# A norm's per-token factor applied after the gate and up products instead of before them, on eight cores

## The diff under test

The gain norm2_g is put on x2 with ScalarE as each block of the output projection is done, so that the gate and up products no longer wait for the norm's per-token factor `inv`; VectorE multiplies the gate product by `inv` (z), the silu by `inv` once more (sz), and the up product by that. The squares of seven blocks are added on VectorE, and TensorE sums only two terms for each norm. The root's table is loaded ahead of the down tiles by a small activation. Of the last scaling, five blocks stay on VectorE with stores from SyncE, and three are weighted by ScalarE, multiplied by `inv` on GpSimd and stored from ScalarE's queue.

```diff
+ON_DVE = 5
...
+        zz = sb("zz_n", [P, 2, OWN])
         sg = sb("sg_n", [P, 2, OWN])
+        sz = sb("sz_n", [P, 2, OWN])
+        warm = sb("warm_n", [P, 1])
...
         @block.sync
-            for k in range(KD):
+            for k in range(ON_DVE):
                 sp.wait_ge(y_scaled, k + 1)
                 sp.dma_start(d["yT"][k * P:(k + 1) * P, :], y[:, k]).then_inc(y_stored, 16)
...
         @block.gpsimd
+            pool.wait_ge(inverted, 2)
+            for k in range(ON_DVE, KD):
+                pool.wait_ge(y_weighted, k - ON_DVE + 1)
+                pool.tensor_tensor(y[:, k], y[:, k], inv[:, 1], ALU.mult).then_inc(y_scaled_pool, 1)
...
         @block.scalar
                 if i >= KD:
-                    act.wait_ge(h_lo, KD)
+                    act.wait_ge(totaled, 1)
                 act.activation(sq[:, k], (x2 if i < KD else y)[:, k], ACT.Square).then_inc(squared, 1)
...
+            act.wait_ge(c_in, 32)
             for t in range(KD):
                 high_w(t + SPLIT)
+                act.wait_ge(added, t + 1)
+                act.activation(h2[:, HI, t], x2[:, t], ACT.Copy, scale=g2[:, t:t + 1]).then_inc(h_hi, 1)
                 square(t)
             root(0)
-            for k in range(KD):
-                act.wait_ge(scaled, k + 1)
-                act.activation(h2[:, HI, k], sq[:, k], ACT.Copy).then_inc(h_hi, 1)
             for n in range(NF):
-                act.wait_ge(tile_done, gate_tile(n) + 1)
+                act.wait_ge(z_made, n + 1)
                 if n >= 2:
                     act.wait_ge(silu, n - 1)
-                act.activation(sg[:, n % 2], bank(gate_tile(n)), ACT.Sigmoid).then_inc(sig, 1)
+                act.activation(sg[:, n % 2], zz[:, n % 2], ACT.Sigmoid).then_inc(sig, 1)
                 high_w(gate_tile(n) + SPLIT)
...
+            act.activation(warm[:], eps[:], ACT.Sqrt)
             for n in range(KD):
...
                 square(KD + n)
+                if n >= ON_DVE:
+                    act.wait_ge(squared, KD + n + 1)
+                    act.activation(y[:, n], y[:, n], ACT.Copy, scale=gf[:, n:n + 1]).then_inc(y_weighted, 1)
             root(1)
+            for k in range(ON_DVE, KD):
+                act.wait_ge(y_scaled_pool, k - ON_DVE + 1)
+                act.dma_start(d["yT"][k * P:(k + 1) * P, :], y[:, k]).then_inc(y_stored, 16)

         @block.vector
+            def sum_squares(i, k):
+
+                dve.wait_ge(squared, KD * i + k + 1)
+                if k > 1:
+                    dve.wait_ge(sq_sum, (KD - 2) * i + k - 1)
+                dve.tensor_tensor(sq[:, 0], sq[:, 0], sq[:, k], ALU.add).then_inc(sq_sum, 1)
+
+            def low_h(k):
+                dve.wait_ge(h_hi, k + 1)
+                dve.scalar_tensor_tensor(out=h2[:, LO, k], in0=x2[:, k], scalar=g2[:, k:k + 1], in1=h2[:, HI, k].bitcast(F32),
+                                         op0=ALU.mult, op1=ALU.subtract).then_inc(h_lo, 1)
...
             for t in range(KD):
                 low_w(t + SPLIT)
                 dve.wait_ge(tile_done, t + 1)
                 dve.tensor_tensor(x2[:, t], bank(t), x2[:, t], ALU.add).then_inc(added, 1)
-            invert(0)
-            for k in range(KD):
-                scale(k, 0, x2, g2, sq).then_inc(scaled, 1)
...
+                if t:
+                    low_h(t - 1)
+                if t > 1:
+                    sum_squares(0, t - 1)
+            low_h(KD - 1)
             for n in range(NF):
-                dve.wait_ge(sig, n + 1)
-                dve.tensor_tensor(sg[:, n % 2], bank(gate_tile(n)), sg[:, n % 2], ALU.mult).then_inc(silu, 1)
+                dve.wait_ge(tile_done, gate_tile(n) + 1)
+                if n == 0:
+                    invert(0)
+                dve.tensor_tensor(zz[:, n % 2], bank(gate_tile(n)), inv[:, 0], ALU.mult).then_inc(z_made, 1)
                 if n:
                     low_a(n - 1)
+                dve.wait_ge(sig, n + 1)
+                dve.wait_ge(z_made, n + 1)
+                dve.tensor_tensor(zz[:, n % 2], zz[:, n % 2], sg[:, n % 2], ALU.mult).then_inc(silu, 1)
+                dve.wait_ge(silu, n + 1)
+                dve.tensor_tensor(sz[:, n % 2], zz[:, n % 2], inv[:, 0], ALU.mult).then_inc(silu_scaled, 1)
                 low_w(gate_tile(n) + 1 + SPLIT)
                 dve.wait_ge(tile_done, gate_tile(n) + 2)
-                dve.wait_ge(silu, n + 1)
-                dve.tensor_tensor(act_in[:, n % 2], bank(gate_tile(n) + 1), sg[:, n % 2], ALU.mult).then_inc(a_made, 1)
+                dve.wait_ge(silu_scaled, n + 1)
+                dve.tensor_tensor(act_in[:, n % 2], bank(gate_tile(n) + 1), sz[:, n % 2], ALU.mult).then_inc(a_made, 1)
             low_a(NF - 1)
             for n in range(KD):
                 low_w(down_tile(n, 1) + SPLIT)
+                if n > 1:
+                    sum_squares(1, n - 1)
...
             invert(1)
-            for k in range(KD):
-                scale(k, 1, y, gf, y).then_inc(y_scaled, 1)
+            for k in range(ON_DVE):
+                dve.scalar_tensor_tensor(out=y[:, k], in0=y[:, k], scalar=gf[:, k:k + 1], in1=inv[:, 1],
+                                         op0=ALU.mult, op1=ALU.mult).then_inc(y_scaled, 1)

         @block.tensor
-                    pe.wait_ge(a_made if up else silu, f + 1)
+                    pe.wait_ge(a_made if up else z_made, f + 1)
...
+            def total(i, last):
+
+                if last:
+                    pe.wait_ge(squared, KD * (i + 1))
+                    pe.matmul(ps[:, FBANKS + i, 0:OWN], ones[:], sq[:, KD - 1], start=False, stop=True).then_inc(totaled, 1)
+                else:
+                    pe.wait_ge(sq_sum, (KD - 2) * (i + 1))
+                    pe.matmul(ps[:, FBANKS + i, 0:OWN], ones[:], sq[:, 0], start=True, stop=False)
+
+            for t in range(N_GATE + 1):
                 product(t)
-                if t:
-                    total(0, t - 1)
-            total(0, KD - 1)
-            for t in range(N_GATE, NTILE):
+            total(0, False)
+            total(0, True)
+            for t in range(N_GATE + 1, NTILE - 1):
                 product(t)
-                if t >= down_tile(1, 1) and TILES[t][2] == 1:
-                    total(1, TILES[t][1] - 1)
-            total(1, KD - 1)
+            total(1, False)
+            product(NTILE - 1)
+            total(1, True)
```

More of the change, by code:

```diff
@@ L1606, in merge_and_ffn @@
             sem("m_hi"), sem("m_lo"), sem("added"), sem("squared_n"), sem("totaled_n"), sem("rooted_n"), sem("inverted_n"))
-        scaled, h_hi, h_lo = sem("scaled_n"), sem("h_hi_n"), sem("h_lo_n")
-        sig, silu, a_made, a_hi, a_lo = sem("sig_n"), sem("silu"), sem("a_made"), sem("a_hi"), sem("a_lo")
-        y_added, y_scaled, y_stored = sem("y_added"), sem("y_scaled"), d["y_stored"]
+        h_hi, h_lo, sq_sum = sem("h_hi_n"), sem("h_lo_n"), sem("sq_sum")
+        z_made, sig, silu, silu_scaled, a_made, a_hi, a_lo = (
+            sem("z_made"), sem("sig_n"), sem("silu"), sem("silu_scaled"), sem("a_made"), sem("a_hi"), sem("a_lo"))
+        y_added, y_weighted, y_scaled, y_scaled_pool, y_stored = (
+            sem("y_added"), sem("y_weighted"), sem("y_scaled"), sem("y_scaled_pool"), d["y_stored"])
         block = ctx.enter_context(nc.Block())
@@ L1725, in low_w @@
                     subtract_high(dve, t).then_inc(w_lo_odd, 1)
-            def scale(k, i, src, g, out):
-                return dve.scalar_tensor_tensor(out=out[:, k], in0=src[:, k], scalar=g[:, k:k + 1], in1=inv[:, i], op0=ALU.mult, op1=ALU.mult)
+            def sum_squares(i, k):
[7 more added lines that the diff above has]
+                                         op0=ALU.mult, op1=ALU.subtract).then_inc(h_lo, 1)
             def invert(i):
@@ L1744, in _ @@
             dve.wait_ge(x_in, 32)
+            dve.wait_ge(c_in, 32)
             for t in range(KD):
@@ L1748, in _ @@
                 dve.tensor_tensor(x2[:, t], bank(t), x2[:, t], ALU.add).then_inc(added, 1)
-            dve.wait_ge(c_in, 32)
-            invert(0)
-            for k in range(KD):
-                scale(k, 0, x2, g2, sq).then_inc(scaled, 1)
[L1753 to L1757, removed]
+                if t:
[3 more added lines that the diff above has]
+            low_h(KD - 1)
             for n in range(NF):
-                dve.wait_ge(sig, n + 1)
-                dve.tensor_tensor(sg[:, n % 2], bank(gate_tile(n)), sg[:, n % 2], ALU.mult).then_inc(silu, 1)
+                dve.wait_ge(tile_done, gate_tile(n) + 1)
+                if n == 0:
+                    invert(0)
+                dve.tensor_tensor(zz[:, n % 2], bank(gate_tile(n)), inv[:, 0], ALU.mult).then_inc(z_made, 1)
                 if n:
                     low_a(n - 1)
+                dve.wait_ge(sig, n + 1)
[3 more added lines that the diff above has]
+                dve.tensor_tensor(sz[:, n % 2], zz[:, n % 2], inv[:, 0], ALU.mult).then_inc(silu_scaled, 1)
                 low_w(gate_tile(n) + 1 + SPLIT)
```

(4 more changed lines are left out.)

## The computation

```python
x = x + mix @ w_out                                # mix: both attention groups' outputs
h = x * rsqrt(mean(x * x) + EPS) * norm2_g         # second norm
x = x + (silu(h @ w_gate) * (h @ w_up)) @ w_down   # D_FF = 2816
y = x * rsqrt(mean(x * x) + EPS) * final_norm_g    # last norm
```

## The kernel as it stood

| | us |
|---|---|
| Time, median of 3 runs (lowest, highest) | 1150.14 (1147.01, 1152.41) |
| Time of the profiled execution | 1147.8 |
| Span of its slowest core (core 3) | 1146.3 |
| TensorE busy in the span | 922.5 |
| Pause from the last output-projection product to the first gate tile's end | 927.27 to 941.28 |
| One sum of squares on TensorE between down tiles | 0.44 |

### Profiler output for the unedited kernel

The page is one execution under the profiler, slowest core; times in us unless marked ns, Lnnn a source line. Parts: engine busy times, 40 slices in busy tenths (PEclk is TensorE's granted clock), DMA queues, the critical chain, the costliest instruction groups (busy, mean ns, idle before and its releaser), DMA issues. The chain is left out here.

```text
span 1146.3 us, 18130 instructions; the slowest of 8 cores (1132.6 to 1146.3 us)
## 1 busy us (share of the span) xinstructions
PE 922.5 (80%) x6354; PEld 825.4 (72%) x6354; DVE 516.1 (45%) x872; ACT 346.1 (30%) x578; POOL 247.4 (22%) x122
## 2 busy tenths in 40 slices
PE   0545699999998999921498799888894679999995
PEld 0545699889888999920165577666684669999995
DVE  3846696113443121116466443444413447777522
ACT  2423443232321000002133433333321444444431
POOL 1524333110001000024122212222000314443440
PEclk9876899999999999975668787787655789999998
DMA  7443534331313111159947632830002825556611
GB/s 203 129 115 105 168 134 141 116 125 45 117 62 95 43 47 44 47 130 149 300 129 202 171 82 80 257 80 19 19 1 66 291 91 183 184 180 204 221 61 38
DMA packets 105175, 139.66 MB, mean 122 GB/s; under 512 B 10216, under 2 KB 89464, under 8 KB 101432
## 3 DMA queue, kind: packets, MB, share of 16 engines
q1 hardware_dynamic: 88464, 127.84, 37.8%
q10 hardware_dynamic: 16624, 10.67, 3.5%
HBM read 109.13 MB, written 29.35 MB: 121 GB/s over the span
## 5 line engine op out<-in xcount | busy, mean ns | idle before, releaser
L641 PE MATMUL ps_project<-wsp,hT_hi 128*128 128x256 f32 (+1 forms) x1088 | 196.4, 283 | 0.0
L641 PEld LDWEIGHTS ps_project<-wsp,hT_hi 128*128 128x128 f32 (+1 forms) x1088 | 164.8, 184 | 6.6 <-issue 6.1
L641 PE MATMUL ps_project<-hT_hi,wsp 128*128 128x416 f32 (+1 forms) x560 | 153.8, 354 | 0.0
L641 PE MATMUL ps_project<-wsp,hT_lo 128*128 128x256 f32 (+1 forms) x544 | 152.9, 281 | 0.0
L1808 PE MATMUL ps_ffn<-h,wsp_n 128*128 128x260 f32 x1056 | 130.2, 286 | 4.4 <-DVE h L1755 4.2
L1808 PEld LDWEIGHTS ps_ffn<-h,wsp_n 128*128 128x128 f32 x1056 | 129.6, 190 | 5.6 <-issue 5.5
L1633 POOL TENSOR_TENSOR wsp_n<-wraw_n,wsp_n 128x1024 fp32r<-128x1024 f32 (+1 forms) x34 | 87.8, 2583 | 144.4 <-ACT wsp_n L1676 144.4
L982 POOL TENSOR_TENSOR kx<-kx,kr 128x1024 f32<-128x1024 f32 (+1 forms) x27 | 61.8, 2294 | 223.7 <-ACT kx L1035 223.7
L641 PEld LDWEIGHTS ps_project<-hT_hi,wsp 128*128 128x128 f32 (+1 forms) x560 | 99.7, 178 | 7.2
L641 PEld LDWEIGHTS ps_project<-wsp,hT_lo 128*128 128x128 f32 (+1 forms) x544 | 101.0, 186 | 0.2
L641 PE MATMUL ps_project<-hT_lo,wsp 128*128 128x416 f32 (+1 forms) x280 | 98.5, 352 | 0.0
(11 more groups left out here) (190 smaller groups left out, 1484.4 us busy)
## 6 DMA issues: line engine op xcount, KB each, us to landing
wraw<-in_w_in SPq DMA_DIRECT2D x25, 512.0 KB, 5.4
wraw_n<-in_w_gate SPq DMA_DIRECT2D x22, 512.0 KB, 4.2
wraw_n<-in_w_up SPq DMA_DIRECT2D x22, 512.0 KB, 4.6
wraw_n<-in_w_down SPq DMA_DIRECT2D x16, 704.0 KB, 5.6
xT<-in_x_all ACTq DMA_DIRECT2D x13, 640.0 KB, 5.5
cache<-in_cache_k SPq DMA_DIRECT2D x8, 1024.0 KB, 12.0
cache<-in_cache_v SPq DMA_DIRECT2D x8, 1024.0 KB, 6.4
out_new_kT<-late SPq DMA_DIRECT2D x20, 208.0 KB, 2.9
```

The source lines that it names most:

```text
L641: last = pe.matmul(out, lhs, rhs, start=k == 0 and m == 0, stop=k == KD - 1 and m == 2)
```

## Forecast, written ahead of the run

TensorE was taken to set the pace before, and a closed loop of about 7.0 us per gate/up pair after. 23 us lost against 15 gained gave 1158 us, range 1141 to 1168.

## Timing with the edit

Change in run time: +1.6%.

The changed kernel's time over that of the kernel before is 1.0159, 95% interval [1.0089, 1.0228]. The median of four runs was 1189.99 us (1171.08 to 1209.17); in two of the four one half of the chip was disturbed, and the ratio rests on the other two, 1171.08 and 1172.62 us. The profiled execution took 1172.62 us; its slowest core, core 7, spans 1171.0 us.

A forecast was written before the change was run, and what follows sets the result against it.

The forecast's parts named there:

- The loop of about 7.0 us, and 23 us lost in the gate and up tiles: Gate and up tiles: chained waits take about 7.0 us a pair against TensorE's 5.8; 20 pairs each lose about 1.15 us.
- A gain of 6.7 us in the pause of the second norm: Between output projection and first gate tile: TensorE's wait shrinks from 14.0 to an estimated 7.3 us.
- 3.7 us from taking six pairs of summing matmuls out of the out tiles: Output projection: six pairs of summing matmuls removed from TensorE give back about 3.7 us.
- 2.6 us gained in the down tiles, from six sums that leave TensorE: Down tiles: six summing matmuls of 0.44 us each removed from TensorE give back 2.6 us.
- 1.8 us at the end: Kernel's end: the Sqrt table load gives back 1.28 us and sharing the last scaling about 0.5.
- The sum: Whole change: 23 us lost in the gate and up tiles against about 15 us gained elsewhere; 8 us more was forecast.
- The way to the other side: Gate and up tiles: loop doesn't close or weight ring absorbs the lag; nearly all gains stay, about 1136 us; faster: chance 0.2.

## Review

### Why the prediction was wrong in its size, and right in its cause

**Main cause.** The change makes the gate and up tiles go at the pace of a closed chain of 7.00 us a pair, where TensorE needs 5.80. ScalarE's sigmoid now waits for z, the gate product times the norm's factor, on VectorE. ScalarE's weight split, and GpSimd's behind it, therefore start late. VectorE's low part of `a` ends only with GpSimd's split (2.39 us instead of 0.43), silu and its scaling stand behind it in order, and the next z behind those. The low part was held as long before the change (2.41 us), at no cost, since the sigmoid then waited for TensorE alone. Three runs show it. With the low part moved behind silu and its scaling, and nothing else changed, a pair took 6.15 us and the kernel was as fast as before (ratio 0.9981). With the even weight splits moved from GpSimd to VectorE, the low part took 0.43 us and a pair 6.17, although VectorE had 1.2 us more work. With the sigmoid taken straight from the gate product, which leaves the norm's factor out of it, and VectorE's instructions unchanged, a pair took 5.80 us and the kernel's ratio to the one before was 0.9845. So it is the loop, and not the amount of VectorE's work.

**The verdict.** 1158 us was forecast, in a range of 1141 to 1168; the runs on which the ratio of 1.0159 [1.0089, 1.0228] rests took 1171 and 1173 us. The direction was right and the size was not. Step by step, in the last stage:

- *The loop of about 7.0 us, and 23 us lost in the gate and up tiles:* held. Twenty rounds of 7.0 us stand in the trace of the slowest core, and from its first up tile to its first down product it is 149.0 us, where the kernel before took 1066.4 - 941.3 = 125.1. That is 23.9 us more. It includes a stop of 2.43 us for GpSimd's split of the first down tile's weights, which the sum did not have.
- *A gain of 6.7 us in the pause of the second norm:* held. From the last out product's end to the first up tile it took 14.0 us, and now 7.9 on the slowest core and 5.7 on core 3. The forecast did not count the clock: it was granted at 0.63 in that stretch before, and at 0.86 and 1.00 now. How much of the gain is due to it was not measured.
- *3.7 us from taking six pairs of summing matmuls out of the out tiles:* held, 29.7 to 25.9 us.
- *2.6 us gained in the down tiles, from six sums that leave TensorE:* this step failed. They took 4.1 us more, 65.9 to 70.0. The prediction did not follow the lag of the loop past the last gate tile. The second down tile needs the last 11 of the 22 blocks of `a`, and TensorE stops for 1.19 and 3.19 us for the low parts of the last two. The loop is slowest at its end, where GpSimd splits the larger weight tiles of the down product in 3.2 us instead of 2.4: the last round, from z to z, takes 8.81 us. Behind the stops the granted clock fell, to 0.93 to 0.98 over the down tiles against 1.00 before. What that costs is an estimate from the kernel with the low part moved: there the down tiles took 66.8 to 67.0 us on the cores that kept a clock of 1.00 and 68.3 to 68.5 on those at 0.98, about 1.5 us. Stops of 4.4 and clock of 1.5, less 2.1 for the sums, make 3.8 of the 4.1 us. Where the loop was open (the sigmoid from the gate product) TensorE made none of these stops, the clock stayed at 1.00 and the down tiles took 63.8 us: the gain of the sums was real, 2.1 us, and the lag hid it.
- *1.8 us at the end:* about right, 13.9 to 12.4. The Sqrt table's 1.28 us accounts for most of it. Sharing the scaling of the last norm, put down for 0.5, shortened no scaling: VectorE's five took 3.51 us beside GpSimd's three products, after 3.29 us for all eight.
- *The sum:* 8 us more was forecast and the stage took 14.7 more (248.8 to 263.5, medians of the cores). The down tiles alone are a miss of 6.7 us.

About 3.6 us are left between the stage's 14.7 and the ratio's 18.3 (0.0159 x 1150). The interval of the ratio holds both. In the profiled execution the slowest core began the stage at 906.9 us, where the cores began between 882.6 and 906.9; before, between 883.9 and 898.6. The start lies before anything that was changed, and with the low part of `a` moved, one core began at 906.7 too. Whether the change has any part in that spread was not tried, so the cause of this remainder stays open.

**The way to the other side** that the prediction named, a loop that doesn't close, with 1136 us, is what the kernel with the sigmoid from the gate product made: 1137.24 us. The gains of the other parts of the change are there, 248.8 - 233.0 = 15.8 us of the stage, and the closed loop, with its lag in the down tiles, spends 30.5.

**On the port.** In this kernel VectorE's `a` (two SBUF operands) took 2.39 us beside GpSimd's split and 0.43 without it. The Trainium skill, on the page "SBUF — State Buffer", in its section on the two separate sides of SBUF, says of the ports which VectorE and GpSimd share: "The shared pair is an **exclusive lock**, not a bandwidth split". The trace agrees: the low part ended 0.28 us after the split that had started before it (1007.69 + 2.39 against 1007.42 + 2.38).

### What to carry to other kernels

Before products are added to an engine that is less than half busy (VectorE was busy 45% of the span), write down the loop: which instruction releases which, in each engine's order, until the first one comes round again, and compare that sum, the waits for a port included, with the pace of the engine that should set the time. In each round, put work that can be held by another engine behind the steps of the chain that do not need it; here moving it behind two products was worth 0.85 us a pair. And follow a lag past the end of its loop, to the first consumer that needs the last results.

### What the runs showed of the hardware that was not expected

Dividing elementwise work between VectorE and GpSimd gave no speed where both read two SBUF operands: five scalings of 128x260 took 3.51 us on VectorE, 0.70 each, while GpSimd made three products in 2.73 us; alone, VectorE took 0.41 each (3.29 / 8). The Trainium skill, "Perfetto Trace Analysis", section "Optimizing Scalar/DVE Operations", says that offloading between those two might not help, and this row agrees.

Giving GpSimd's weight splits to VectorE outright shortened the round from 7.00 to 6.17 us: a split takes 1.2 us there and 2.4 on GpSimd, and no operation of VectorE is held any more.
